# Where the second gate row is multiplied in: from the sum in the norm to the experts' rows and the shared down weights

## The chip, the cores and the metric

The kernel runs on one core of one Trainium2 chip. The metric is the device time of one execution in microseconds (us). All arithmetic is fp32, or fp32r where a tile says so (a value is then sent as a high part and the rest, two matmuls instead of one slow one).

## What is computed

The reference is a two-layer block (256 tokens, width 1024). The change touches only the second half of each layer, the mixture of experts:

```python
mod = jnp.einsum('bd,dn->bn', jax.nn.silu(c), ada_w[l]) + ada_b[l]
sh1, sc1, g1, sh2, sc2, g2 = jnp.split(mod[:, None, :], 6, axis=-1)
...
u = x * (1 + sc2) + sh2
y = moe_ffn(u, w_router[l], router_bias[l], w_gate[l], w_up[l], w_down[l],
            ws_gate[l], ws_up[l], ws_down[l])
x = layer_norm(ALPHA * x + (1 + g2) * y, ln2_g[l], ln2_b[l])
```

`moe_ffn` routes every token to 8 of 64 experts (each 1024 to 256 to 1024), weighs and sums their outputs, and adds a shared expert of the same size. The row `1 + g2` has 1024 elements, is the same for all tokens, and multiplies the columns of `y`.

## The kernel before

Five instruction streams run side by side (TensorE, VectorE, ScalarE, GpSimd, and SyncE, which issues the large weight loads) and meet only through semaphores. Each engine works its own list in the order in which it is written out by hand. Per layer there is the token mixing (`mix_in`, `mix_out`), a norm (`norm(2l)`), the router and the first two matmuls of the shared expert, the loop over the experts (`compact`), and a second norm (`norm(2l+1)`).

**The loop.** The 64 experts go in 32 pairs (`NP`), each expert with 64 token slots, so a pair fills 128 rows. Each pair's weights are 6 MB, loaded by SyncE (`load_pair`) into two slots as they come free. TensorE's step for a pair p is: gather the tokens of a later pair (`gather`, line 616, into banks 0 and 1), turn the hidden rows (`turn`), add the rows of pair p-1 back to their tokens in banks 4 to 7 (`scatter`, line 1005), multiply pair p by its down weights (`down_pair`, line 1018, into banks 0 and 1, half by half), and multiply pair p+1 by its gate and up weights (`up`, line 982). The gather of the next step overwrites banks 0 and 1 and so waits for `y_ready` of pair p.

**The experts' rows.** When a half of `down_pair` (512 columns) is done, ScalarE (line 1223) scales it by the rows' router weight `gate_of` into `y_half[:, 0]`, rounded to fp32r, and VectorE (line 1751) computes the same product again and subtracts the high part from it into `y_half[:, 1]`. The scatter of that half needs both. The last pair of a layer is followed by nothing but its own scatter, in two halves, each raising `moe_y`.

**The shared expert.** Its down weights (1 MB, `shared_wd()`) go into the first expert's place of slot 1, so their load is issued only when the third-last pair's gate and up products are done (line 519), and ahead of the last pair's own weights. In the last two steps of a layer there is nothing to gather. `shared_down` (line 904, 8 matmuls a half) stands in the gather's place: half 0 at the head of the second-last step, half 1 at the head of the last. It adds into banks 4 to 7 and waits for `shd_landed`.

**The norm.** `norm(n)` on VectorE takes one token tile t (128 tokens) after the other: for each half, multiply the sum in the bank by the gate row `g_bc` into `acc` (line 1561 for the second norm), add ALPHA times `xs` (line 1565), take statistics (line 1566). Then it closes the statistics (lines 1567, 1568), GpSimd takes the power -0.5 (line 537, `rstd`), and VectorE normalises the tile (line 1570). Each step waits for the one before it (`link`). After the second norm of layer 0, TensorE transposes each normalised tile (line 610) and the next layer's projections begin (line 669). After that of layer 1 the final scale and offset follow, tile 0 on GpSimd (lines 595, 597), tile 1 on VectorE (line 1583), and the output goes out.

`g_bc[:, 1]` is written during the layer's mixing (`mod_read` counts that). GpSimd's list holds, per layer, part of the rotary product and of the softmax, the scale and offset of the first norm (`affine`), and the four `rstd`. During the expert loop it has nothing to do. Tile `uT` (tokens transposed) isn't read in the compact loop. There is a second path, `all_tokens`, for very uneven routing, which this input doesn't take.

Of the kernel before, what the change touches and what calls it, by code (L numbers as in the profile page):

```python
# [34 lines left out]
def build(nc, x, cT, ada_w, adaT_b, ada_b, w_in, ik_gb, w_br_a, w_br_b, w_br_c, w_out, ln_gb,  # L35
# [93 lines left out]
    with ExitStack() as ctx:  # L129
# [85 lines left out]
        qiT = part(2, S)  # L215
        kiT = part(S)

        score = score_hT[:, 0:KALL]
        relu = sg
        ki_tok = rt[:].rearrange("p a t e -> p (a t e)")  # L220
# [40 lines left out]
        wd_free = sem("wd_free")  # L261
        gbias_landed = sem("gbias_landed")
        shd_landed = sem("shd_landed")
        lent_landed = [sem(f"lent_landed{i}") for i in range(3)]
        silu_exp = sem("silu_exp")
        ones_set = sem("ones_set")
# [69 lines left out]
        xg_done, xg0_ready, xg1_ready = per_layer("xg_done"), per_layer("xg0_ready"), per_layer("xg1_ready")  # L336
        sig_ready, h_tok_ready = per_layer("sig_ready"), per_layer("h_tok_ready")
        turned, hgT_ready, unchoose_ready = per_layer("turned"), per_layer("hgT_ready"), per_layer("unchoose_ready")
        y0_done, y_hi, y_ready = per_layer("y0_done"), per_layer("y_hi"), per_layer("y_ready")
        c_chain, = (per_layer(n) for n in ("compact_chain",))  # L340
        moe_y = sem("moe_y")
# [186 lines left out]
        @block.gpsimd  # L528
        def _(pool):
            nc.gpsimd.memset(powc[:], -0.5).then_inc(pool_chain, 1)  # L530
            pool.wait_ge(pool_chain, 1)

            def rstd(n, t):

                o = slice(t, t + 1) if t is not None else slice(0, NT)
                pool.wait_ge(var_ready, n)
                nc.gpsimd.tensor_tensor(rs[:, o], ve[:, o], powc[:, o], ALU.pow).then_inc(rstd_ready, 1)  # L537

            def times_cos(l, r):

                if l == 0 and r == 0:
                    pool.wait_ge(consts_landed, 16 * len(CONST_LOADS))
                pool.wait_ge(raw_ready, NROPE * l + r + 1)
                if r >= 2:
                    pool.wait_ge(rope_done, NROPE * l + r - 1)
                nc.gpsimd.tensor_tensor(ropetmp[:, r % 2, :], raw[:, r % 2, :], rope[:, 2 if r in NARROW else 0, :], ALU.mult)\
                    .then_inc(cos_ready, 1)

            def probabilities(l, i):

                pool.wait_ge(den_ready, HC * l + i + 1)
                for t in range(NT):
                    a = lg[:, i % 4, KOFF[t]:KOFF[t] + KEYS[t]]
                    ins = nc.gpsimd.tensor_scalar(a, a, rden[:, i % 4, t:t + 1], 1.0, ALU.mult, ALU.mult)
                ins.then_inc(p_ready, 1)

            def affine(n, t):

                if t == 0:
                    wait_item(pool, n // 2, ("ln", 0))  # L560
                pool.wait_ge(xT_done, KD * (n + 1) + KD // 2 * (t + 1))
                rows = ring_ap(n // 2, ("ln", 0)).rearrange("p (m d) -> p m d", m=2)
                nc.gpsimd.tensor_tensor(xs[:, t, :], xs[:, t, :], rows[:, 0, :], ALU.mult).then_inc(half_affine, 1)
                pool.wait_ge(half_affine, NT * (n // 2) + t + 1)
                ins = nc.gpsimd.tensor_tensor(xs[:, t, :], xs[:, t, :], rows[:, 1, :], ALU.add)
                if t:
                    ins.then_inc(norm_done, 1)

            for l in range(L):
                if l:  # L570
                    pool.wait_ge(norm_done, 2 * l)
                else:
                    pool.wait_ge(acc_ready, 4)
                for m, piece in enumerate((2, 5)):
                    pool.dma_start(g_bc[:, m, :], ada_b[l, piece * D:(piece + 1) * D].partition_broadcast(P))\
                        .then_inc(gbias_landed, 16)
                for u, (kind, j) in enumerate(UNITS_OF):
                    hp = pair_after(u - 1)
                    if hp is not None:
                        probabilities(l, 2 * hp)  # L580
                        probabilities(l, 2 * hp + 1)
                    if kind == "rope":
                        times_cos(l, j)
                    if u == KI_KEYS:
                        rstd(5 * l + 1, None)
                for n in range(4):
                    rstd(5 * l + 2 + n, n % 2)
                    if n < 2:
                        affine(2 * l, n)
                    if l == L - 1 and n == 2:  # L590

                        wait_item(pool, l, ("ln", 1))
                        ln_bc = ring_ap(l, ("ln", 1)).rearrange("p (m d) -> p m d", m=2)
            pool.wait_ge(xn_ready, 4 * L - 1)
            nc.gpsimd.tensor_tensor(xs[:, 0, :], xs[:, 0, :], ln_bc[:, 0, :], ALU.mult).then_inc(pool_chain, 1)
            pool.wait_ge(pool_chain, 2)
            nc.gpsimd.tensor_tensor(xs[:, 0, :], xs[:, 0, :], ln_bc[:, 1, :], ALU.add).then_inc(first_tile_done, 1)
# [3 lines left out]
        def _(pe):  # L601
# [296 lines left out]
            def shared_down(l, half, begin):  # L898

                pe.wait_ge(sh_h, l + 1)  # L900
                pe.wait_ge(shd_landed, 16 * (l + 1))
                for t in range(NT):
                    for k in range(KF):
                        ins = mm(pb[:, 4 + 2 * half + t, :], shared_hT[:, k, t * P:(t + 1) * P],  # L904
                                 shared_wd()[:, k, half * 512:(half + 1) * 512], start=(begin and k == 0), stop=True,
                                 skip_group_check=True)
                if half:
                    ins.then_inc(sh_down, 1)
# [176 lines left out]
        def _(act):  # L1085
# [113 lines left out]
            def compact(l):  # L1199
# [7 lines left out]
                def step(i, q):  # L1207

                    static = isinstance(i, int)
                    p = i * 4 + q if static else None  # L1210
                    n = i * 4 + (q + 1)
                    act.wait_ge(gu_free, i * 4 + (NP * l + q + 1))
                    nc.scalar.activation(sig, pb[:, 2, 0:F], ACT.Sigmoid).then_inc(sig_ready[l], 1)  # L1213
                    if not static or p < NP - 2:
                        gathered(q // 2 + 1, q % 2, i * 8 + (2 * q + 5))
                    act.wait_ge(turned[l], n)
                    cp(hgT.rearrange("p k s -> p (k s)"), pb[:, 3, 0:F]).then_inc(hgT_ready[l], 1)
                    for half in range(2):

                        act.wait_ge(*((wd_free, i * 4 + (NP * l + q + 1)) if half else (y0_done[l], n)))  # L1220
                        if not half:
                            act.wait_ge(unchoose_ready[l], n)
                        nc.scalar.mul(y_half[:, 0, half * 512:(half + 1) * 512], pb[:, half, :], gate_of[:, 0:1])\  # L1223
                            .then_inc(y_hi[l], 1)

                act.wait_ge(norm_done, 2 * l + 1)
                gathered(0, 0, 1)
# [65 lines left out]
        def _(dve):  # L1293
# [257 lines left out]
            def norm(n):  # L1551
# [3 lines left out]
                for t in range(NT):  # L1555
                    for half in range(2):
                        o = slice(half * 512, half * 512 + 512)
                        y, gy = pb[:, 4 + 2 * half + t, :], acc[:, half, :]
                        if n % 2:
                            dve.wait_ge(moe_y, 2 * (n // 2) + half + 1)  # L1560
                            link(v.tensor_tensor(gy, y, g_bc[:, 1, o], ALU.mult))
                        else:
                            dve.wait_ge(y_done, 4 * (n // 2) + 2 * t + half + 1)
                            link(v.scalar_tensor_tensor(gy, y, 0.5, g_bc[:, 0, o], ALU.mult, ALU.mult))
                        link(v.scalar_tensor_tensor(xs[:, t, o], xs[:, t, o], ALPHA, gy, ALU.mult, ALU.add))
                        link(v.bn_stats(stats[:, 2 * t + half, :], xs[:, t, o]))
# [112 lines left out]
            def all_tokens(l):  # L1679
# [19 lines left out]
                    assert link.n == 4 * K  # L1699
                dve.wait_ge(a_yacc[l], E + 1)  # L1700
                dve.wait_ge(sh_down, l + 1)
                for t, half in PARTS:
                    o = pb[:, 4 + 2 * half + t, :]
                    ins = v.tensor_tensor(o, o, yacc[:, t, half * 512:(half + 1) * 512], ALU.add)
                    if t:
                        ins.then_inc(moe_y, 1)

            def compact(l):
# [18 lines left out]
                def step(i, q):  # L1727
# [18 lines left out]
                        weights(e0 + 2, n)  # L1746
                    for half in range(2):

                        dve.wait_ge(y_hi[l], i * 8 + (2 * q + half + 1))
                        o = slice(half * 512, (half + 1) * 512)  # L1750
                        v.scalar_tensor_tensor(y_half[:, 1, o], pb[:, half, :], gate_of[:, 0:1], y_half[:, 0, o].bitcast(F32),  # L1751
                                               ALU.mult, ALU.subtract).then_inc(y_ready[l], 1)

                dve.wait_ge(norm_done, 2 * l + 1)
                weights(0, None)
# [123 lines left out]
```

## Time and profile before

| | us |
|---|---|
| median of 3 runs (1701.91 to 1702.29) | 1702.14 |
| the profiled execution's own time | 1702.86 |
| its span, first to last instruction | 1700.9 |

| engine | busy us | share of the span |
|---|---|---|
| TensorE matmuls | 1634.3 | 96% |
| VectorE | 783.6 | 46% |
| ScalarE | 398.1 | 23% |
| GpSimd | 110.8 | 7% |

The two expert loops fill about 369 to 854 us and 1194 to 1680 us of the span. The profiled execution is 0.72 us above the median, and 1.96 us of its time lie outside its span.

### The profile page before, as it was taken

Reading aid. Unit: us, or ns where it says so; the run is one execution under the profiler, and the core shown is the slowest. Engines: PE = TensorE matmul, PEld = TensorE weight load, DVE = VectorE, ACT = ScalarE, POOL = GpSimd, SP = SyncE. Lnnn points to the kernel's source line nnn. Section 1 sums busy time; section 2 is a strip of 40 time slices with the busy share of each in tenths; the row PEclk is TensorE's granted clock in tenths of the full one; section 3 lists DMA queues with packets and bytes.
Section 4 is the critical chain, followed back from the end, with each engine's and each line's share of the span. In section 5 each row is a group of like instructions: output and inputs, shape, how many; then the busy total and the mean of one; then the engine's idle time right before and its main releaser. Section 6 shows DMA issues by size and latency. Waiting matters only on the chain.

```text
span 1700.9 us, 22274 instructions
## 1 busy us (share of the span) xinstructions
PE 1634.3 (96%) x8224; PEld 978.7 (58%) x8224; DVE 783.6 (46%) x2033; ACT 398.1 (23%) x963; POOL 110.8 (7%) x171
## 2 busy tenths in 40 slices
PE   3999999999999999999989999999999999999995
PEld 3866888664444444444476778886544444444442
DVE  6365787353433333333254536854433333333435
ACT  1455320021111111111135642101111111111110
POOL 0122110020000000000011211002000000000001
PEclk9999999999999999999989999999999999999998
DMA  9754677389999999999566426754999999999990
GB/s 362 259 203 168 232 258 279 127 336 419 422 422 422 422 421 422 422 422 422 235 223 231 159 100 226 270 203 188 420 421 422 422 422 422 422 422 422 422 407 26
DMA packets 127968, 549.67 MB, mean 323 GB/s; under 512 B 7584, under 2 KB 14496, under 8 KB 78752
## 3 DMA queue, kind: packets, MB, share of 16 engines
q1 hardware_dynamic: 102720, 499.14, 72.9%
q10 hardware_dynamic: 24608, 47.58, 7.8%
q0 software_dynamic: 576, 2.10, 0.3%
q8 instruction: 40, 0.66, 0.2%
q14 instruction: 24, 0.20, 0.0%
HBM read 547.75 MB, written 1.05 MB: 323 GB/s over the span
## 4 chain that ended last, share of the span: by engine, by line
PE 91%; DVE 4%; DMA 3%; ACT 1%; issue 1%; ACTq 0%; POOL 0%; DVEq 0%; SPq 0%; POOLq 0%
PE pb L616 38%; PE pb L982 25%; PE pb L1018 13%; PE pb L1005 7%; DMA experts<-in_ws_down 2%; DMA ring<-in_ada_w 1%; PE pb L762 1%; PE pb L773 1%; PE pb L672 1%; PE pb L904 1%; PE pb L789 1%; PE pb L995 1%; PE pb L993 1%; PE pb L669 1%; DVE acc L1352 0%
## 5 line engine op out<-in xcount | busy, mean ns | idle before, releaser
L982 PE MATMUL pb<-experts,ring 128*64 128x512 f32 x2016 | 451.1, 593 | 0.9 <-DVE ring L1724 0.9
L616 PE MATMUL pb<-uT,ring 128*128 128x256 f32 x1408 | 320.3, 381 | 0.0
L982 PEld LDWEIGHTS pb<-experts,ring 128*64 128x64 f32 x2016 | 146.3, 137 | 284.9 <-issue 269.1
L616 PEld LDWEIGHTS pb<-uT,ring 128*128 128x128 f32 x1408 | 264.9, 190 | 40.2 <-issue 3.2
L1018 PE MATMUL pb<-experts,ring 128*64 128x512 f32 x1008 | 233.8, 598 | 0.9 <-ACT ring L1087 0.9
L1733 DVE TENSOR_TENSOR ring<-ring,pb 128x256 f32<-128x256 f32 x64 | 26.9, 421 | 374.1 <-ACT ring L1213 374.1
L1751 DVE SCALAR_TENSOR_TENSOR y_half<-pb,gate_of,y_half 128x512 fp32r<-128x512 f32 x128 | 96.1, 751 | 182.3 <-ACT y_half L1223 182.3
L616 PEld LDWEIGHTS pb<-choose,u_half 128*128 128x128 f32 x1024 | 125.9, 190 | 53.1 <-issue 51.7
L1223 ACT ACTIVATE y_half<-pb,gate_of 128x512 fp32r<-128x512 f32 x128 | 87.9, 687 | 277.7 <-PE pb L1018 277.7
L616 PE MATMUL pb<-choose,u_half 128*128 128x256 f32 x1024 | 139.0, 289 | 3.4 <-DVE choose L1675 2.3
L1018 PEld LDWEIGHTS pb<-experts,ring 128*64 128x64 f32 x1008 | 67.7, 136 | 128.8 <-issue 127.4
L1005 PE MATMUL pb<-y_half,unchoose 128*128 128x512 f32 x512 | 134.2, 403 | 0.9 <-DVE y_half L1751 0.9
L1213 ACT ACTIVATE ring<-pb 128x256 f32<-128x256 f32 x64 | 24.6, 384 | 398.0 <-PE pb L982 398.0
L1352 DVE SCALAR_TENSOR_TENSOR acc<-experts,silu_c,acc 128x512 f32<-128x512 f32 x140 | 106.7, 762 | 4.3
L1005 PEld LDWEIGHTS pb<-y_half,unchoose 128*128 128x128 f32 x512 | 91.3, 189 | 19.9 <-DVE y_half L1751 1.8
L616 PE MATMUL pb<-ring,uT 128*128 128x512 f32 (+4 forms) x352 | 98.4, 434 | 0.0
L616 PE MATMUL pb<-experts,ring 128*128 128x256 f32 x384 | 92.2, 383 | 0.0
L1087 ACT COPY ring<-pb 128x256 f32<-128x256 f32 (+1 forms) x128 | 61.4, 480 | 116.4 <-PE pb L995 64.6
L537 POOL TENSOR_TENSOR small<-small,powc 128x1 f32<-128x1 f32 (+1 forms) x10 | 5.8, 583 | 1210.9 <-DVE small L1568 1197.7
L616 PEld LDWEIGHTS pb<-ring,uT 128*128 128x128 f32 x352 | 59.0, 191 | 34.5 <-issue 30.0
L616 PEld LDWEIGHTS pb<-experts,ring 128*128 128x128 f32 x384 | 70.6, 190 | 9.9 <-issue 1.2
L1087 ACT COPY yacc<-eh 32x256 f32<-32x256 f32 x168 | 67.6, 402 | 2.8
(180 smaller groups left out, 1320.2 us busy)
## 6 DMA issues: line engine op xcount, KB each, us to landing
experts<-in_w_gate SPq DMA_DIRECT2D x62, 2048.0 KB, 16.7
experts<-in_w_up SPq DMA_DIRECT2D x62, 2048.0 KB, 21.2
experts<-in_w_down SPq DMA_DIRECT2D x62, 2048.0 KB, 18.8
ring<-in_w_in SPq DMA_DIRECT2D x26, 2048.0 KB, 10.1
experts<-in_ada_w ACTq DMA_DIRECT2D x20, 2048.0 KB, 9.2
ring<-in_ada_w SPq DMA_DIRECT2D x8, 1024.0 KB, 12.8
ring<-in_w_br_b SPq DMA_DIRECT2D x4, 1024.0 KB, 7.6
ring<-in_w_br_c SPq DMA_DIRECT2D x4, 1024.0 KB, 12.9
```

Source lines behind the costliest of these rows:

```text
L616: ins = mm(dst, lhs(k), rhs(k), start=(k == 0), stop=(k == n - 1))
L669: ins = mm(pb[64 * h:64 * h + 64, b, o], w[:, k, 0:DH], uT[:, k, o], start=(k == 0), stop=(k == KD - 1))
L672: ins = mm(pb[:, b, o], w[:, k, c0:c0 + P], uT[:, k, o], start=(k == 0), stop=(k == KD - 1))
L982: ins = mm(pb[64 * e:64 * e + 64, 2, :], xg[:, k % HALF_K, o:o + CAP], expert(l, slot, e, last)[:, 0:2, k * F:(k + 1) * F], start=(k == 0) ...
L1005: ins = mm(pb[:, 4 + 2 * half + t, :], unchoose[:, parity, t * P:(t + 1) * P], y_half[:, part, half * 512:(half + 1) * 512], start=(begin ...
L1018: ins = mm(pb[64 * e:64 * e + 64, half, :], hgT[:, k, CAP * e:CAP * (e + 1)], expert(l, slot, e, last)[:, 2, k * D + half * 512:k * D + (h ...
L1087: return nc.scalar.copy(dst, src)
L1213: nc.scalar.activation(sig, pb[:, 2, 0:F], ACT.Sigmoid).then_inc(sig_ready[l], 1)
L1223: nc.scalar.mul(y_half[:, 0, half * 512:(half + 1) * 512], pb[:, half, :], gate_of[:, 0:1])\
L1352: ins = v.scalar_tensor_tensor(a, w[:, k, :], silu_c[:, 1, k:k + 1], a, ALU.mult, ALU.add)
L1733: link(v.tensor_tensor(sig, sig, pb[:, 2, 0:F], ALU.mult))
L1751: v.scalar_tensor_tensor(y_half[:, 1, o], pb[:, half, :], gate_of[:, 0:1], y_half[:, 0, o].bitcast(F32), ALU.mult, ALU.subtract).then_inc( ...
```

## The change

The gate row is multiplied in earlier. For the experts: VectorE multiplies a half's product by `gate_of` and by the gate row in one instruction into a plain fp32 tile `y_rows` (lent from `uT`), ScalarE copies it into the rounded high part, and VectorE subtracts that from `y_rows`. For the shared expert: GpSimd multiplies the landed down weights by the gate row, half by half (two instructions of 128x512 each), and TensorE waits for that (`shd_scaled`) instead of the load. The second norm then leaves its multiplication out and reads the bank directly. The path `all_tokens` gets one multiplication of its own sum.

```diff
@@ gpsimd, after each tile's rstd and affine
+                    if n == 1:
+                        pool.wait_ge(mod_read, ada_order.index(own_ada[l][-1]) + 1)
+                        pool.wait_ge(shd_landed, 16 * (l + 1))
+                        for half in range(2):
+                            o = slice(half * 512, (half + 1) * 512)
+                            for k in range(KF):
+                                ins = nc.gpsimd.tensor_tensor(shared_wd()[:, k, o], shared_wd()[:, k, o], g_bc[:, 1, o], ALU.mult)
+                            ins.then_inc(shd_scaled, 1)
@@ tensor, shared_down
-                pe.wait_ge(shd_landed, 16 * (l + 1))
+                pe.wait_ge(shd_scaled, 2 * l + half + 1)
@@ scalar, step
-                        act.wait_ge(*((wd_free, i * 4 + (NP * l + q + 1)) if half else (y0_done[l], n)))
-                        if not half:
-                            act.wait_ge(unchoose_ready[l], n)
-                        nc.scalar.mul(y_half[:, 0, half * 512:(half + 1) * 512], pb[:, half, :], gate_of[:, 0:1])\
-                            .then_inc(y_hi[l], 1)
+                        act.wait_ge(yg_ready[l], i * 8 + (2 * q + half + 1))
+                        o = slice(half * 512, (half + 1) * 512)
+                        cp(y_half[:, 0, o], y_rows[:, o]).then_inc(y_hi[l], 1)
@@ vector, norm
                         if n % 2:
                             dve.wait_ge(moe_y, 2 * (n // 2) + half + 1)
-                            link(v.tensor_tensor(gy, y, g_bc[:, 1, o], ALU.mult))
+                            gy = y
@@ vector, step
                     for half in range(2):
 
+                        dve.wait_ge(*((wd_free, i * 4 + (NP * l + q + 1)) if half else (y0_done[l], n)))
+                        if not half:
+                            dve.wait_ge(unchoose_ready[l], n)
+                        o = slice(half * 512, (half + 1) * 512)
+                        v.scalar_tensor_tensor(y_rows[:, o], pb[:, half, :], gate_of[:, 0:1], g_bc[:, 1, o], ALU.mult, ALU.mult)\
+                            .then_inc(yg_ready[l], 1)
+                    for half in range(2):
+                        o = slice(half * 512, (half + 1) * 512)
                         dve.wait_ge(y_hi[l], i * 8 + (2 * q + half + 1))
-                        o = slice(half * 512, (half + 1) * 512)
-                        v.scalar_tensor_tensor(y_half[:, 1, o], pb[:, half, :], gate_of[:, 0:1], y_half[:, 0, o].bitcast(F32),
-                                               ALU.mult, ALU.subtract).then_inc(y_ready[l], 1)
+                        v.tensor_tensor(y_half[:, 1, o], y_rows[:, o], y_half[:, 0, o].bitcast(F32), ALU.subtract)\
+                            .then_inc(y_ready[l], 1)
```

## Rows read from the trace of the kernel before

**Rows 1.** The page: busy time, granted clock by slice, the chain's shares.

```profile
PE 1634.3 (96%) x8224; PEld 978.7 (58%) x8224; DVE 783.6 (46%) x2033; ACT 398.1 (23%) x963; POOL 110.8 (7%) x171
...
PEclk9999999999999999999989999999999999999998
...
PE 91%; DVE 4%; DMA 3%; ACT 1%; issue 1%; ACTq 0%; POOL 0%; DVEq 0%; SPq 0%; POOLq 0%
PE pb L616 38%; PE pb L982 25%; PE pb L1018 13%; PE pb L1005 7%; DMA experts<-in_ws_down 2%; DMA ring<-in_ada_w 1%; PE pb L762 1%; PE pb L773 1%; PE pb L672 1%; PE pb L904 1%; PE pb L789 1%; PE pb L995 1%; PE pb L993 1%; PE pb L669 1%; DVE 
```

**Rows 2.** The chain, end of layer 0's loop (start us, us, what).

```profile
804.13 6.89 PE pb L982 x32
...
811.04 15.44 DMA experts<-in_ws_down
...
843.02 3.63 PE pb L904 x8
```

**Rows 3.** Line 904: what ended TensorE's idle time (us, times).

```profile
  DMA experts<-in_ws_down: 1.3, 2
```

**Rows 4.** Timeline: the first shared down matmuls of layer 0 (idle before, its releaser).

```profile
826.61 3.67 PE L904 MATMUL pb<-experts,rt 128*128 128x512 f32 x8 [0.78 <-DMA experts<-in_ws_down]
```

**Rows 5.** GpSimd's groups by form (busy us, mean ns, idle before).

```profile
L546 POOL TENSOR_TENSOR ropetmp<-eh,rope 128x256 f32<-128x256 f32 x46 | 33.8, 735 | 148.2 <-ACT eh L1087 131.0 <-DMA rbias<-in_router_bias 17.1
...
L565 POOL TENSOR_TENSOR xs<-xs,ring 128x1024 f32<-128x1024 f32 x4 | 9.4, 2344 | 0.3
```

**Rows 6.** VectorE's groups by line and form.

```profile
L1751 DVE SCALAR_TENSOR_TENSOR y_half<-pb,gate_of,y_half 128x512 fp32r<-128x512 f32 x128 | 96.1, 751 | 182.3 <-ACT y_half L1223 182.3
...
L1365 DVE TENSOR_TENSOR unchoose<-acc,choose 128x512 fp32r<-128x512 f32 x8 | 5.5, 692 | 0.3
...
L1561 DVE TENSOR_TENSOR acc<-pb,g_bc 128x512 f32<-128x512 f32 x8 | 5.5, 686 | 0.1
```

**Rows 7.** ScalarE's group for the expert rows.

```profile
L1223 ACT ACTIVATE y_half<-pb,gate_of 128x512 fp32r<-128x512 f32 x128 | 87.9, 687 | 277.7 <-PE pb L1018 277.7
```

**Rows 8.** Timeline of a middle step (start us, us, engine line).

```profile
799.81 0.97 DVE L1718 TENSOR_SCALAR ring<-slots,place,gates 128x64 f32<-128x64 f32 x4
...
804.90 0.75 DVE L1751 SCALAR_TENSOR_TENSOR y_half<-pb,gate_of,y_half 128x512 fp32r<-128x512 f32 x1 [0.97 <-ACT y_half L1223]
...
810.93 1.33 PE L616 MATMUL pb<-choose,u_half 128*128 128x256 f32 x9
```

**Rows 9.** The chain at the end of layer 1.

```profile
1677.50 1.14 PE pb L1005 x4
...
1678.93 0.69 DVE acc L1561
...
1679.65 0.70 DVE xs L1565
...
1683.28 0.22 DVE mv L1567
```

**Rows 10.** Timeline of the turn from layer 0 to layer 1.

```profile
860.23 1.97 PE L610 MATMUL pb<-ident,xs 128*128 128x128 f32 x8 [4.95 <-DVE xs L1570]
...
864.06 3.68 PE L669 MATMUL pb<-uT,ring 128*64 128x128 f32 x32 [1.86 <-ACT uT L1102]
...
865.50 0.81 DVE L1570 TENSOR_SCALAR xs<-xs,mv,small 128x1024 f32<-128x1024 f32 x1 [0.67 <-POOL small L537]
...
867.67 1.76 PE L610 MATMUL pb<-ident,xs 128*128 128x128 f32 x8
```

**Rows 11.** Windows (busy PE, PEld, DVE, ACT, POOL; granted clock, DMA share, GB/s).

```profile
855.28:858.84 3.56, 0.00 (x0) 0.00 (x0) 3.22 (x7) 0.00 (x0) 0.06 (x1) 1.00 1.05 402
858.84:869.08 10.24, 6.99 (x47) 6.29 (x48) 6.62 (x12) 2.90 (x8) 1.04 (x2) 0.50 0.59 215
1680.27:1684.86 4.59, 0.00 (x1) 0.00 (x0) 3.72 (x8) 0.00 (x0) 0.55 (x1) 1.00 0.02 4
```

**Rows 12.** Timeline of TensorE ahead of layer 0's output projection.

```profile
318.40 1.98 PE L616 MATMUL pb<-ring,experts 128*128 128x512 f32 x4 [1.39 <-DVE experts L1514]
```

More of the change, by code:

```diff
@@ L216, in build @@
         kiT = part(S)
+        y_rows = uT[:].rearrange("p k n -> p (k n)")[:, D:2 * D]
         score = score_hT[:, 0:KALL]
@@ L263, in build @@
         shd_landed = sem("shd_landed")
+        shd_scaled = sem("shd_scaled")
         lent_landed = [sem(f"lent_landed{i}") for i in range(3)]
@@ L338, in build @@
         turned, hgT_ready, unchoose_ready = per_layer("turned"), per_layer("hgT_ready"), per_layer("unchoose_ready")
+        yg_ready, = (per_layer(n) for n in ("yg_ready",))
         y0_done, y_hi, y_ready = per_layer("y0_done"), per_layer("y_hi"), per_layer("y_ready")
@@ L1701, in all_tokens @@
                 dve.wait_ge(sh_down, l + 1)
+                for t in range(NT):
+                    ins = v.tensor_tensor(yacc[:, t, :], yacc[:, t, :], g_bc[:, 1, :], ALU.mult)
+                ins.then_inc(a_yacc[l], 1)
+                dve.wait_ge(a_yacc[l], E + 2)
                 for t, half in PARTS:
```

## The prediction

> **What bounds the kernel now.** I read the page first: TensorE is busy for 96% of the span and stands for 91% of the chain that ended last, the engines that the change loads have room (VectorE 46%, GpSimd 7%), and the load of the shared down weights, a 1 MB transfer, has 2% of the chain by itself [rows 1]. Then the chain in order of time. Inside the loop it is TensorE alone. At the second-last step of layer 0 it goes through the load instead: the load is issued at 811.04 and takes 15.44 us, to 826.48 [rows 2]. TensorE has nothing left to do from 825.83 and starts the shared matmuls at 826.61, an idle time of 0.78 us that the load ended [rows 4]; in the two layers together it is 1.3 us [rows 3]. From 826.61 on the chain is TensorE without a gap to the end of the layer. Last, the chain behind each layer's loop: it is VectorE's norm, one instruction after another, each about 0.72 us from the next [rows 9].
>
> So only three places can move the time: the head of the second-last step of each layer, where a load is already late, the last pair's rows with nothing behind them, and the norm.
>
> **The new wait (GpSimd, twice).** TensorE now waits for two GpSimd multiplications of 128x512 behind the same landing. The trace has GpSimd's two-input multiplication at 735 ns for 256 elements and 2344 ns for 1024 [rows 5]; the straight line between them gives 735 + 256 x 2.095 = 1.27 us for 512. Two are 2.54 us. One hand-over more (transfer to GpSimd, GpSimd to TensorE, where it was transfer to TensorE) costs about 0.08 us by the neighbouring starts of the norm, so 2.62 us per layer, 5.24 us in all. Nothing hides it: GpSimd is idle and can't start earlier, since the data isn't there, and TensorE's own order puts the shared matmuls at the head of the step. Behind them on its queue stand the transposes, the scatter, the down and the up products, all on the chain. The second half's two multiplications end 2.5 us later and are wanted 16.4 us after the first half's (826.61 to 843.02) [rows 2, 4], so they cost nothing. The last pair's own weights queue behind this load on SyncE, but what releases them are the third-last pair's products, ahead of the wait, so they land when they did. Bounds: GpSimd as fast as VectorE's 0.69 us [rows 6] would make the wait 1.4 us; twice the 256-element row per instruction (1.47 us each) makes it 3.0 us. I take the straight line, which stands on two rows of the same operation.
>
> By the Trainium skill (GPSIMD Engine Reference, 3.1 Elementwise) a two-input fp32 addition of 2048 elements takes 4497 ns there and 2293 ns on VectorE. An estimate from that page in proportion, 1.12 us for 512, would make the two waits 4.7 us instead of 5.24 and the whole sum below about 0.6 us smaller. The trace bears out the slower GpSimd, at a smaller ratio: 2344 ns for 1024 elements against twice VectorE's 686 ns for 512 is 1.7.
>
> **The experts' rows (VectorE and ScalarE, 64 pairs).** Before, a half goes ScalarE 687 ns [rows 7], then VectorE 751 ns [rows 6]. Now it is VectorE's fused product (the same form with another operand, I take 751), ScalarE's copy (at most the 687), and VectorE's subtraction, an fp32 to fp32r subtraction as on line 1365, 692 ns [rows 6]. VectorE gets 2 x 0.69 = 1.4 us more per pair, ScalarE nothing. In a middle step VectorE's weights end at 800.78 and its last row product at 805.65; the gather that needs it starts at 810.93 [rows 8]. With the new order (product 0, product 1, subtraction 0, subtraction 1) the second product starts where ScalarE's second did, 0.72 us before 804.90, and the last subtraction ends about 0.75 + 0.69 + 0.69 later, at 806.3. 4.6 us of TensorE's up product still cover it, and VectorE's own next work comes after that product too. So 62 of 64 pairs cost nothing. If that cover were gone, each further us would cost 62 us.
>
> **The last pair of each layer.** Here nothing covers. In layer 1 the down product ends at 1677.50. Before, the scatter of half 0 went right on (1677.50 to 1678.64) because its rows were ready at 1677.3, and the norm began at 1678.93 [rows 9]. Now VectorE stands with product 1 from 1677.55 to 1678.28 before it gets to subtraction 0, which ends at about 1678.97; the scatter of half 0 runs 1679.03 to 1680.2, that of half 1, whose rows are ready by 1679.7, right behind it to 1681.35. The norm begins at 1680.25 instead of 1678.93, 1.3 us later. That is what putting both products ahead of both subtractions costs.
>
> **The norm.** One multiplication less per quarter: from 1678.93 to the next instruction at 1679.65 is 0.72 us [rows 9]. Tile 0 saves two, 1.45 us, against the 1.3 us just lost: its statistics close at about 1683.15 instead of 1683.28. Tile 1 saves another 1.45 us. At the end of layer 1 both count, as everything there is one chain: -0.15 - 1.45 = -1.6 us. In layer 0 only tile 0 counts: its transposes start at 860.23, but those of tile 1 start at 867.67, while that tile was normalised by 866.31 [rows 10]; TensorE was still at line 669. So there it is -0.15 us.
>
> **Sum:** +5.24 - 0.15 - 1.6 = +3.5 us, 1706.4 against the profiled execution's 1702.86. The median lies 0.72 us below that one, so +3.5 us puts it at 1705.6. About 0.2% (3.4 us) is what a measurement here can tell from no change, so even this is on the border.
>
> **TensorE's clock,** the unknown that is as large as the sum. The granted clock is full (2.4 GHz) in all but two stretches. TensorE idles from 855.28 to 860.23 between the layers; after 3.56 us of that the clock falls to half (1.2 GHz), stays there from 858.84 to 869.08, and so covers 5.0 us of continuous TensorE work from 864.06 on [rows 10, 11]. At the end it falls after 4.59 us of idleness [rows 11]. The longest idleness inside the kernel after which it stayed is 1.39 us [rows 12]. The change touches this on two sides. The idle time between the layers shrinks by the 1.3 us that the scatter ends later, to 3.7 us, which is about the time that it took to fall. And at each new wait TensorE idles 0.78 + 2.6 = 3.4 us (3.2 in layer 1), where no row tells what happens.
>
> **The rivals.**
> (a) *The clock stays up between the layers.* For it: 3.7 us of idleness is barely more than the 3.56 us seen before a fall. Against: after the first transposes TensorE idles again (1.86 us) [rows 10], and this may be enough to lose it. Gain: half of the 5.0 us from 864.06 to 869.08, 2.5 us, plus some 0.35 us on the first transposes. Tile 1 is then normalised at 864.9 and in time. Sum +3.5 - 2.85 = +0.65 us, 1702.8. This is the rival on the other side: no measurable change. It decides if TensorE works again before the clock falls.
> (b) *The clock falls at a new wait.* 3.4 us of idleness is just under 3.56. Price, bounded by the row of before: nothing to 2.5 us each. One such fall makes 1708.1, both 1710.6. The Trainium skill (TensorE: Matmul & The Clock Gate, Why this matters for your kernels) advises against long idle gaps between bursts of matmuls, for this reason; it speaks against this change.
> (c) *GpSimd is much cheaper than its rows,* or its work starts unseen early: 1.4 us per layer, sum +1.1 us, 1703.2. Together with (a) it would end at 1700.4, faster by 1.8 us, still within 0.2%.
> (d) *VectorE becomes the bound of the loop.* It would take more than 4.6 us of extra work per pair; 1.4 are added. The price if it came about at 1 us over: +62 us. Hardly.
>
> **How the numbers follow.** The sum as worked out: 0.48. (a): 0.27. (b): 0.15. (c): 0.07. (d) and the rest: 0.03. The sum's own uncertainty, 0.8 us about 3.5, puts half of the first case on each side of 3.4: 0.26 slower, 0.22 same; (b) and (d) are slower, (a) and (c) nearly always same, leaving 0.05 for faster, which needs (a) and new waits almost wholly hidden. So 0.46 slower, 0.49 same, 0.05 faster. The likeliest case by itself spans 1704.7 to 1706.6. The range goes down to (a) and (c), and up to one fall of (b): 1702.3 to 1708.4.
>
> **What the profile after would show.** Line 904's first matmul 2.6 us behind the landing, with GpSimd as what ended the wait and four GpSimd rows near 1.27 us per layer; steps of the loop of unchanged length; in each layer the norm's first instruction 2.7 us behind the last down product's end, where it was 1.4; line 1561 gone from the norm; the turn's transposes of tile 1 not earlier against line 669. For (a) a granted clock of 1.00 between the layers, for (b) one of 0.50 behind line 904. I am wrong if GpSimd's rows aren't on that line, if the clock behaves otherwise than before, or if the last pair's halves don't queue as drawn.

## The result and the profile after

The changed kernel takes 1710.33 us (median of 5 runs, 1708.01 to 1712.20) against 1702.29 us before (5 runs, 1701.91 to 1703.72). The ratio is 1.0046, with a 95% interval of 1.0035 to 1.0058: 8 us slower, beyond the upper end of the predicted range (1708.4). The profiled execution took 1710.33 us, its span is 1708.5 us, 7.6 us longer than before.

First the page of the changed kernel (the rows that answer to [rows 1]). TensorE's busy time is 1.8 us longer for the same work, VectorE has 77.5 us more:

```profile
PE 1636.1 (96%) x8224; PEld 979.1 (57%) x8224; DVE 861.1 (50%) x2153; ACT 389.3 (23%) x963; POOL 120.6 (7%) x179
...
PEclk8999999999999999999989999999999999999998
...
L1766 DVE SCALAR_TENSOR_TENSOR uT<-pb,gate_of,g_bc 128x512 f32<-128x512 f32 x128 | 96.2, 751 | 136.2 <-PE pb L1029 136.2
...
L1098 ACT CAST y_half<-uT 128x512 fp32r<-128x512 f32 x128 | 79.2, 618 | 332.4 <-DVE uT L1766 332.4
...
L1771 DVE TENSOR_TENSOR y_half<-uT,y_half 128x512 fp32r<-128x512 f32 x128 | 88.0, 687 | 5.6
...
L599 POOL TENSOR_TENSOR experts<-experts,g_bc 128x512 f32<-128x512 f32 x8 | 9.9, 1268 | 938.2 <-DMA experts<-in_ws_down 938.2
```

The prices of the four new instructions come out as predicted: 751 ns (751), 618 (at most 687), 687 (692) and 1268 (1270). Next the chain in order of time at the end of layer 0 (start us, us, what), which answers to [rows 2, 4, 10]:

```profile
811.95 15.07 DMA experts<-in_ws_down
...
827.15 2.50 POOL experts L599 x2
829.65 0.14 issue
829.78 5.12 PE pb L915 x8
...
847.63 3.63 PE pb L915 x8
...
857.16 0.75 DVE uT L1766
857.91 0.61 DVE y_half L1771
858.52 0.14 issue
858.65 1.18 PE pb L1016 x4
...
859.94 0.70 DVE xs L1574
...
862.84 0.22 DVE mv L1576
...
863.90 0.82 DVE xs L1579
864.72 0.55 issue
865.27 0.70 PE pb L621 x2
```

Three things are to be seen. The shared matmuls start 2.63 us behind GpSimd's start, as expected. But the first eight take 5.12 us and the second eight, the same work, 3.63 us. And TensorE's first transpose of the next layer stands 0.55 us behind its data, where before it stood 0.06 us (860.17 to 860.23). The waits of TensorE (us in total, times, longest) and a table of windows (busy PE, PEld, DVE, ACT, POOL, granted clock, DMA share, GB/s) explain the slow eight:

```profile
PE pb L915 <- POOL experts L599: 6.2, 2, 3.2
```

```profile
826.74:829.28 2.54, 0.01 (x1) 0.00 (x0) 1.02 (x2) 0.38 (x1) 2.13 (x2) 1.00 1.02 426
829.28:832.70 3.42, 2.92 (x4) 1.40 (x5) 0.00 (x0) 0.00 (x0) 2.80 (x3) 0.50 0.88 359
832.70:834.00 1.30, 1.30 (x4) 0.58 (x4) 0.00 (x0) 0.00 (x0) 0.00 (x0) 1.00 0.24 101
863.40:873.66 10.26, 6.52 (x45) 5.82 (x46) 4.77 (x9) 2.90 (x8) 1.01 (x2) 0.50 0.59 215
1656.16:1658.72 2.56, 0.01 (x1) 0.00 (x0) 1.02 (x2) 0.38 (x1) 2.03 (x2) 1.00 1.01 419
1658.72:1662.14 3.42, 2.82 (x4) 1.30 (x5) 0.00 (x0) 0.00 (x0) 2.90 (x3) 0.50 0.87 362
```

TensorE ends its products at 826.74 and idles. 2.54 us later the granted clock falls to half, and it comes back at 832.70, 2.92 us of TensorE work later. The same happens in layer 1. The fall between the layers [rows 11] is there as before, from 863.4 to 873.7.

Landmark by landmark, after minus before, in the two profiled executions:

| stretch | us added |
|---|---|
| start to the end of the last up product ahead of the wait, layer 0 (825.83 to 826.74) | +0.91 |
| idle at the shared product, layer 0 (0.78 to 3.04) | +2.26 |
| half clock behind it | +1.44 |
| down product's end to tile 0 normalised, layer 0 | -0.06 |
| tile 0 normalised to its first transpose (0.06 to 0.55) | +0.49 |
| transposes to layer 1's loop, and its loop to the wait (-0.22 and +0.27) | +0.05 |
| idle at the shared product, layer 1 (0.54 to 3.16) | +2.62 |
| half clock behind it | +1.39 |
| down product's end to tile 0 normalised, layer 1 | -0.06 |
| tile 1 and the end | -1.46 |
| sum | +7.58 |

The first row isn't the change's: the loop of layer 0 itself takes the same (457.23 and 457.25 us from its first gather), and its first gather starts anywhere between 367.4 and 369.5 us in the twelve profiles here.

### The profile page after: what moved, and what is told of

Read it like the earlier page. It is cut to its first block, busy times and chain, and to the rows that moved or that the text cites. A ratio compares the mean times of both kernels' runs of the same rounds, so it can differ in the third digit from the quotient of the medians.

```text
span 1708.5 us, 22516 instructions
## 1 busy us (share of the span) xinstructions
PE 1636.1 (96%) x8224; PEld 979.1 (57%) x8224; DVE 861.1 (50%) x2153; ACT 389.3 (23%) x963; POOL 120.6 (7%) x179
## 4 chain that ended last, share of the span: by engine, by line
PE 91%; DVE 4%; DMA 3%; ACT 1%; issue 1%; POOL 0%; ACTq 0%; DVEq 0%; SPq 0%; POOLq 0%
PE pb L627 38%; PE pb L993 25%; PE pb L1029 13%; PE pb L1016 7%; DMA experts<-in_ws_down 2%; DMA ring<-in_ada_w 1%; PE pb L773 1%; PE pb L915 1%; PE pb L784 1%; PE pb L683 1%; PE pb L800 1%; PE pb L1006 1%; PE pb L1004 1%; PE pb L680 1%; DVE acc L1361 0%
## 5 line engine op out<-in xcount | busy, mean ns | idle before, releaser
L1766 DVE SCALAR_TENSOR_TENSOR uT<-pb,gate_of,g_bc 128x512 f32<-128x512 f32 x128 | 96.2, 751 | 136.2 <-PE pb L1029 136.2
L1098 ACT CAST y_half<-uT 128x512 fp32r<-128x512 f32 x128 | 79.2, 618 | 332.4 <-DVE uT L1766 332.4
L1771 DVE TENSOR_TENSOR y_half<-uT,y_half 128x512 fp32r<-128x512 f32 x128 | 88.0, 687 | 5.6
L599 POOL TENSOR_TENSOR experts<-experts,g_bc 128x512 f32<-128x512 f32 x8 | 9.9, 1268 | 938.2 <-DMA experts<-in_ws_down 938.2
```

The lines of the kernel that those rows point to most:

```text
L1098: return nc.scalar.copy(dst, src)
L1766: v.scalar_tensor_tensor(y_rows[:, o], pb[:, half, :], gate_of[:, 0:1], g_bc[:, 1, o], ALU.mult, ALU.mult)\
L1771: v.tensor_tensor(y_half[:, 1, o], y_rows[:, o], y_half[:, 0, o].bitcast(F32), ALU.subtract)\
```

## The experiments

Each was timed beside the kernel before, on one chip per group. The medians of the kernel before were 1702.41 (beside e1 to e4), 1702.44 (e5 to e8) and 1703.12 (e9 and e10). Differences from the changed kernel go by its 1710.33, which was measured beside a median of 1702.29. The theory is that the new wait does it all, by its length and by the clock that it loses; the rival is that the longer lists of VectorE and the last pair's rows cost as well.

**Scaling left out (e1_no_scaling).**

```diff
-                        for half in range(2):
-                            o = slice(half * 512, (half + 1) * 512)
-                            for k in range(KF):
-                                ins = nc.gpsimd.tensor_tensor(shared_wd()[:, k, o], ...
...
-                pe.wait_ge(shd_scaled, 2 * l + half + 1)
+                pe.wait_ge(shd_landed, 16 * (l + 1))
```

> The changed kernel without the multiplication of the shared down weights on GpSimd; TensorE waits for their landing as before. The shared expert's part is therefore not scaled by the gate row. Theory 1 (the slowdown is the longer wait, 4.9 us in the two layers, plus the clock that falls behind it, 2.85 us): 7.7 us less than the changed kernel, line of the first shared matmuls back at 3.67 us and full clock, and 1 to 1.5 us less than the kernel before, what the norm gives. Theory 2 (the rest of the change costs too: VectorE's 88 us more busy time, or the last pair's rows): no more than 5 us less than the changed kernel, and above the kernel before.

Measured: 1701.42 us, ratio to before 0.9994 (0.9985 to 1.0003), 8.9 us less than the changed kernel. Its timeline (start us, us, idle before):

```profile
826.43 3.67 PE L907 MATMUL pb<-experts,rt 128*128 128x512 f32 x8 [0.54 <-DMA experts<-in_ws_down]
```

The matmuls are fast again. Everything else of the change is still in this kernel, so everything else costs nothing that can be measured and may give 1 us.

**Scaling alone (e7_before_scaling).** The kernel before with GpSimd's multiplications and the wait, nothing else.

> The kernel before with one part of the change alone: GpSimd multiplies the shared down weights and TensorE waits for that. The experts' rows and the norm stay as they were, so the shared expert's part is scaled twice. Theory 1 (this one part makes the slowdown): slower than the kernel before by the 4.9 us of waiting plus up to 2.85 us of clock, 7 to 8 us, a clock of 0.50 behind at least one of the two waits. Theory 2 (VectorE's longer lists in the loop make it): less than 4 us slower.

Measured: 1709.85 us, ratio 1.0048 (1.0034 to 1.0062), 7.4 us slower. Timeline:

```profile
828.21 5.37 PE L913 MATMUL pb<-experts,rt 128*128 128x512 f32 x8 [3.23 <-POOL experts L597]
...
1656.65 3.67 PE L913 MATMUL pb<-experts,rt 128*128 128x512 f32 x8 [3.17 <-POOL experts L597]
```

This one part makes the slowdown. In its profile the clock fell at the first wait only; at the second TensorE idled 3.2 us and kept it. And at the first wait it fell when TensorE had already been back at work for 1.07 us (windows as above):

```profile
828.21:829.28 1.07, 1.07 (x3) 0.59 (x4) 0.00 (x0) 0.00 (x0) 1.07 (x2) 0.99 1.03 429
829.28:832.69 3.41, 3.41 (x6) 1.35 (x5) 0.00 (x0) 0.00 (x0) 1.23 (x2) 0.50 0.49 197
```

**Idle matmuls in the wait (e2_fill, e9_fill_one).**

```diff
+                        if before_last:
+                            pe.wait_ge(y_ready[l], 2 * (n - 1))
+                            for _ in range(3):      # 1 in e9_fill_one
+                                mm(pb[:, 0, :], ident[:], g_bc[:, 1, 0:512], start=True, stop=True)
                         shared_down(l, int(last), False)
```

> The changed kernel with three idle matmuls (identity times the gate row, into bank 0, read by no one) on TensorE ahead of the first half of the shared down product, 2.75 us in all, so that TensorE works while GpSimd multiplies. Nothing else is shorter. Theory 1: the granted clock stays at 1.00 behind them, the eight shared matmuls take 3.67 us where they took 5.1, and the time falls by 2.85 us against the changed kernel. Theory 2 (the slow matmuls there are slow for another reason, GpSimd reading the same tile): they stay at 5.1 us and the time stays.

Measured: 1706.59 us, ratio 1.0025 (1.0016 to 1.0035), 3.7 us less than the changed kernel. GpSimd's multiplications take what they took and start where they did behind the landing, TensorE starts the shared product at the same distance, and yet it is fast:

```profile
825.27 2.84 PE L1049 MATMUL pb<-g_bc,ident 128*128 128x512 f32 x6
...
825.41 4.94 POOL L599 TENSOR_TENSOR experts<-experts,g_bc 128x512 f32<-128x512 f32 x4 [468.71 <-DMA experts<-in_ws_down]
...
828.06 3.67 PE L915 MATMUL pb<-experts,rt 128*128 128x512 f32 x8
```

GpSimd reads and writes beside it here too (till 830.35), so it isn't GpSimd that slows the matmuls. That gives the clock's share: 2.8 us by the windows of the changed kernel, 3.7 us by the medians, whose intervals leave some 2.5 us of doubt on either side. So it is about 3 us of the 8.

> e2_fill with one idle matmul instead of three, 0.92 us, so that TensorE idles some 2.1 us at each of the two waits where it idled 3.0 to 3.2 us (clock fell) and, with three, 0.3 us (it stayed). If any idleness of 2 us loses the clock, the time is that of the changed kernel, 1710; if it takes more, it is that of e2_fill, 1706.6. Both could also come side by side, one at each wait, as in e3_interleave and e7_before_scaling, where the clock fell at one of the two only: then between them.

Measured: 1706.87 us, ratio 1.0025 (1.0016 to 1.0034), as with three. But its profile shows both cases (timeline windows as above): 1.88 us of idleness in layer 0 kept the clock, 2.11 us in layer 1 lost it, 1.9 us in. The profiled execution took 1707.10 us; the eleven lie between 1705.97 and 1709.57.

```profile
1653.65:1655.55 1.90, 0.00 (x1) 0.00 (x0) 0.47 (x1) 0.00 (x0) 1.90 (x2) 1.00 1.06 440
1655.55:1659.00 3.45, 3.24 (x4) 1.52 (x5) 0.00 (x0) 0.00 (x0) 2.51 (x3) 0.51 0.82 342
825.97:827.85 1.88, 0.00 (x1) 0.03 (x1) 0.46 (x1) 0.00 (x0) 1.88 (x3) 1.00 1.02 423
```

**VectorE's order (e3_interleave).** The two loops over the halves become one: product, subtraction, product, subtraction.

> The changed kernel with VectorE's list in another order: product 0, subtraction 0, product 1, subtraction 1. If the last pair's halves queue as drawn, the scatter of half 0 starts right behind the down product, the statistics of tile 0 close 0.65 us earlier after it in both layers, and 0.65 us of it reach the end of the kernel. Whether the turn between the layers gains too is open: TensorE's first transpose came 0.55 us behind its data in the changed kernel. If that is TensorE's own delay after leaving the branch (4.5 us behind its last scatter), the transposes come about 7.9 us behind the down product instead of 8.1; if not, at 7.1. If the loop minds the order, it shows in 60 steps. Sum: 0.7 to 1.5 us less than the changed kernel.

Measured: 1708.41 us, ratio 1.0041 (1.0028 to 1.0055), 1.9 us less than the changed kernel by the medians; but its runs spread from 1706.71 to 1712.20, and in the profiled one the clock fell at one of the waits only, so the time alone doesn't show the order's worth. The trace does. From the down product's end to tile 0 normalised it is 0.4 us less (7.2 us where it was 7.6), where 0.65 were expected, and that goes through to the end in layer 1. Between the layers nothing goes through: tile 0 is normalised at 860.78 and the transposes start at 862.08, 4.7 us behind the last scatter. At the first wait of this profile TensorE idled 2.78 us and kept its clock:

```profile
827.70 3.67 PE L915 MATMUL pb<-experts,rt 128*128 128x512 f32 x8 [2.78 <-POOL experts L599]
```

**The shared product moved (e4_moved, e6_before_moved, e5_moved_interleave).**

```diff
-                    elif last or before_last:
-                        shared_down(l, int(last), False)
+                    elif last:
+                        shared_down(l, 0, False)
+                        shared_down(l, 1, False)
+                    elif before_last:
+                        scatter(i * 4 + q, (q + 1) % 2)
...
-                    if not first:
+                    if not first and not before_last:
                         scatter(i * 4 + q, (q + 1) % 2, begin=p == 1)
```

> The changed kernel with both halves of the shared down product at the head of the last step, and the scatter ahead of the transposes in the second-last step in place of the first half. The multiplied weights are then there 15 us before they are wanted. Theory 1: no wait, no fall of the clock in the two places, so 6.2 us of waiting (3.0 and 3.2) and 2.85 us of clock less, 9 us in all, and about 3 us less than the kernel before. Theory 2 (something in that step takes over: the transposes wait for VectorE, which the scatter of 1.85 us must cover): 1.5 us per layer come back.

Measured: 1700.79 us, ratio 0.9991 (0.9982 to 1.0000), 9.5 us less than the changed kernel, but only 1.6 us less than the kernel before, where 3 were expected. The chain says what took over: with the scatter ahead, nothing lies between the transposes and the down product, and TensorE waits for ScalarE's copy of the hidden rows (0.4 us per layer). The scatter itself takes 0.2 us more there than behind the transposes, 2.04 us instead of 1.85. In two layers this makes 1.3 us, which is what is missing:

```profile
825.86 2.04 PE pb L1016 x8
827.89 0.22 PE pb L1004 x2
828.11 0.23 PE pb L1006 x2
828.35 0.02 issue
828.37 0.38 ACT ring L1101
828.75 0.04 issue
828.79 3.65 PE pb L1029 x16
```

> The kernel before, with the one reordering of e4_moved (both halves of the shared down product in the last step, the scatter ahead of the transposes in the second-last), and nothing of the change. It removes the idle time of 0.78 and 0.54 us at the load, and pays for it 0.46 us per layer that the down product waits for the transposed rows, and 0.2 us of a scatter that no longer overlaps: 0 to 0.5 us less than the kernel before. So the gain of e4_moved over the kernel before, 1.6 us, is the change's (the norm's shorter chain), and this one shows at most a quarter of it.

Measured: 1703.20 us, ratio 1.0003 (0.9994 to 1.0012): no gain, the medians even 0.8 us the other way. So the move by itself doesn't make e4_moved faster than the kernel before.

> Both halves of the shared down product in the last step (as in e4_moved) and VectorE's products and subtractions taking turns (as in e3_interleave). If TensorE can't begin the next layer sooner than 4.5 us behind its last scatter, the turn between the layers gains only what the scatter's end does, 0.1 to 0.2 us, and tile 0 lies ready 1.2 us ahead of its transposes; at the end of the kernel the whole 0.5 to 0.65 us count. Sum: 0.5 to 0.8 us less than e4_moved, 2 to 2.5 us less than the kernel before.

Measured: 1700.89 us, ratio 0.9991 (0.9982 to 1.0000), the same as e4_moved where 0.5 to 0.8 us less were expected (the two profiled spans, 1699.0 and 1699.5, differ by 0.5, most of which came ahead of the first loop; no run settles why no more came). It is 2.3 us less than e6_before_moved, which ran beside it: that is what the rest of the change, with VectorE's order turned, gives once its wait is covered. Its turn between the layers:

```profile
858.26 0.81 DVE L1582 TENSOR_SCALAR xs<-xs,mv,small 128x1024 f32<-128x1024 f32 x1 [0.66 <-POOL small L540]
...
860.26 1.97 PE L621 MATMUL pb<-ident,xs 128*128 128x128 f32 x8 [4.62 <-issue]
```

Tile 0 is normalised at 859.07 and TensorE comes 1.2 us later; the trace knows no instruction for which it waited.

**Without the branch (e8_moved_interleave_no_branch).**

```diff
-                crowded = pe.value_load(flag[0:1, 0:1], min_val=0, max_val=1)
-                with pe.If(crowded < 1):
-                    compact(l)
-                with pe.Else():
-                    all_tokens(l)
+                compact(l)
```

> e5_moved_interleave with TensorE running the compact loop without asking for the flag, so without the branch around it; the path for crowded routing is left out on TensorE. If the 4.5 us between the last scatter and the next layer's first transpose is what TensorE needs to leave the branch, the transposes come 0.06 us behind tile 0 instead of 1.2 us, and the time falls by 0.6 to 1.2 us. If it is something else (the clock at half, the weights' load), they stay where they are and so does the time. The start of the loop may gain up to 1 us too, if reading the flag costs TensorE there.

Measured: 1699.75 us, ratio 0.9985 (0.9976 to 0.9994), 1.1 us less than e5_moved_interleave beside it.

```profile
859.48 0.81 DVE L1578 TENSOR_SCALAR xs<-xs,mv,small 128x1024 f32<-128x1024 f32 x1 [0.67 <-POOL small L540]
...
860.35 1.97 PE L621 MATMUL pb<-ident,xs 128*128 128x128 f32 x8 [3.49 <-DVE xs L1578]
```

TensorE's idle time between scatter and transposes falls from 4.62 to 3.49 us and ends 0.06 us behind tile 0. So leaving the branch costs TensorE some 4.5 us from its last matmul, hidden as long as the norm takes longer. The edit takes the reading of the flag and the whole second path away together with the branch, so what in it takes the time stays open.

**The turn filled (e10_turn_filled).**

```diff
+                if l:
+                    for _ in range(3):
+                        mm(pb[:, 0, :], ident[:], g_bc[:, 1, 0:512], start=True, stop=True)
                 transpose_x(2 * l, 0)
+                if l:
+                    for _ in range(2):
+                        mm(pb[:, 4, :], ident[:], g_bc[:, 1, 0:512], start=True, stop=True)
```

> e8_moved_interleave_no_branch with idle matmuls on TensorE between the layers: three (2.75 us) behind the last scatter and two (1.84 us) behind the transposes of tile 0, read by no one. If keeping the clock is worth what the prediction gave it, the granted clock stays at 1.00 through the turn, the first projections (32 matmuls) take 1.97 us instead of 3.68, and the time falls by 2.3 to 2.9 us to about 1697.2. If the matmuls there are slow for another reason, or the next step waits for tile 1 anyway, by less than 1 us.

Measured: 1697.56 us, ratio 0.9969 (0.9956 to 0.9981), 5.6 us less than the kernel before it ran beside, and the fastest of all; by the two ratios 2.7 us less than e8_moved_interleave_no_branch (the two ran in different groups, and the intervals leave some 2.5 us of doubt on either side). Timeline and window:

```profile
853.56 1.19 PE L1016 MATMUL pb<-y_half,unchoose 128*128 128x512 f32 x4 [0.78 <-DVE y_half L1774]
854.59 2.74 PE L1083 MATMUL pb<-g_bc,ident 128*128 128x512 f32 x6
...
861.83 1.97 PE L680 MATMUL pb<-uT,ring 128*64 128x128 f32 x32 [0.77 <-ACT uT L1118]
```

```profile
854.75:863.90 9.15, 7.46 (x53) 4.23 (x52) 6.48 (x13) 2.90 (x8) 1.10 (x2) 1.00 0.92 341
```

The clock stays, and the first projections take 1.97 us instead of 3.68 [rows 10]. The idle matmuls (line 1083) follow the last scatter without a pause, so without the branch TensorE is free at once: that speaks for the branch, too, as what held it for 4.5 us. This kernel leaves the path for crowded routing out on TensorE, as the one before it does; those that keep it, e4_moved and e5_moved_interleave, are 1.6 us faster than the kernel before, with intervals that just reach 1.

## Why the prediction was wrong, step by step

- **The new wait's length**: right. 2.26 and 2.62 us were added where 2.62 each was worked out (in layer 0 the load took 15.07 us instead of 15.44), 1268 ns per multiplication where the straight line said 1270. The wait was where it was looked for, and the second half was free.
- **TensorE's clock at the new wait**: the step that failed. The text gave it as rival (b), with a chance of 0.15, since 3.4 us of idleness was "just under 3.56", left it out of the sum, and let the range reach to one fall only. It fell at both waits of the profiled execution, 2.5 us into idle times that were even shorter than expected (3.04 and 3.16 us). The mechanism was named, but what one fall before it had taken (3.56 us) was read as a limit. The price was within its bounds, 1.4 us each, as the clock was back after 3 us of work, and not after 5 as between the layers.
- **The loop**: right. With VectorE's 1.4 us more per pair, layer 0's loop is 0.02 us longer and layer 1's 0.27 us. e1_no_scaling bears it out.
- **The last pair and the norm**: right within 0.15 us. The first norm instruction comes 2.8 us behind the down product's end (predicted 2.7), tile 0 gains 0.06 us (0.15), tile 1 and the end 1.46 us (1.45). The last scatter was to end 1.3 us later for the clock's sake; the prediction's own times (1681.35 and 1680.27) give 1.1, and measured in layer 0 it is 0.9.
- **The turn between the layers**: mis-sized by half a microsecond. It was to gain 0.15 us and lost 0.43, as the scatter ends later and TensorE needs 4.5 us from there, a limit that the idle time of 4.95 us [rows 10] had covered.
- **Rival (a)**, the clock kept between the layers, didn't come about, although the idle time shrank from 4.95 to 4.53 us. Its price was right: e10_turn_filled gives 2.7 us (2.85).
- **The clock rows that the range leaned on** were incomplete. "Full in all but two stretches" and "1.39 us" as the longest idle time that kept the clock hold for the clock column, but not for the start of the kernel: see the last section.

With both falls (2.83) in place of none, the turn corrected (0.6) and the waits as measured (-0.36), the predicted 3.5 us become 6.6. The profiled pair differs by 7.6, of which 0.9 came ahead of the first loop. The two falls alone, at their measured price, would have put the forecast of 1705.6 at 1708.4, the edge of the range; the turn comes on top. The medians differ by 8.0 us, with an interval of some 2 us on either side.

## What to carry to other kernels

A wait that is added to an operand which already arrives late cost its full length here, however small the engine's share of busy time; look for where the data is wanted, and either move the consumer (here to the next step) or leave the work where it was. If TensorE is the one that waits, add the clock: in these runs idle times of 2 to 3.2 us sometimes lost it and sometimes not, so price both. When a chain behind a branch gets shorter, ask what else was hidden under it.

## What the runs showed of the hardware

- The granted clock fell after very different idle times of TensorE: 1.9 us in (of 2.11), 2.5 us (of 3.04 and 3.16), 3.56 us (of 4.95), and once only when the idle time of 3.23 us was over by 1.07 us (e7_before_scaling). It stayed through 1.88 us, and once each through 2.78 us (e3_interleave) and 3.2 us (e7_before_scaling). So the length of the idle time alone doesn't decide it. A fall at a wait cost 1.4 to 1.7 us (the eight matmuls took 5.1 to 5.4 us instead of 3.67). The Trainium skill (TensorE: Matmul & The Clock Gate, Why this matters for your kernels) advises against long idle gaps between bursts of matmuls; here gaps of 2 to 3 us already hurt in some places.
- The clock column can miss a stretch at the start of a profile. In the kernel before it says 1.00 at 37.77 us, yet the 32 matmuls of the first projections take 3.68 us, what they take at half clock [rows 10], and 1.97 us ten microseconds later. In the changed kernel the same 32 matmuls take the same 3.68 us and the column says 0.50:

```profile
37.77 3.68 PE L669 MATMUL pb<-uT,ring 128*64 128x128 f32 x32 [3.74 <-ACT uT L1102]
...
47.72 1.97 PE L669 MATMUL pb<-uT,ring 128*64 128x128 f32 x32
...
37.77:41.38 3.61, 3.61 (x33) 3.28 (x33) 1.25 (x4) 1.25 (x4) 0.00 (x0) 1.00 1.04 408
...
38.38:42.06 3.68, 3.68 (x33) 3.35 (x33) 1.26 (x4) 1.25 (x4) 0.00 (x0) 0.50 1.02 402
```

The last line is the changed kernel's. So the idle time of 3.74 us ahead of these matmuls is none after which the clock stayed, and a row of the clock is best read beside the duration of matmuls.
- TensorE's first instruction behind the end of a branch came 4.5 to 4.7 us after its last matmul within it in seven kernels (the changed one, e1 to e5 and e9), with the tile that it works on done 0.5 to 1.3 us before.
- GpSimd's multiplications can hold VectorE up. In e4_moved four instructions of line 1734, which read and write SBUF, take 2.05 us (layer 0) and 2.40 us (layer 1) beside them; before, the same four take 0.97 us [rows 8]. VectorE's instructions that read a bank beside them, such as line 1750, keep their 0.6 us. It was off the chain there.

```profile
1654.72 2.40 DVE L1734 TENSOR_SCALAR ring<-slots,place,gates 128x64 f32<-128x64 f32 x4
```
